# The forget gates' sums move into the prompt attention's program, running attention's first blocks load within it, and ScalarE scales the input of the output projection

## The chip, the cores and the metric

The kernel runs on one core of a Trainium2 chip. A core has TensorE (matrix products), VectorE, ScalarE and GpSimd (element-wise work), SyncE (here it issues DMAs) and 16 DMA engines. Each engine runs its own list of instructions in order and waits on semaphores that other engines or DMAs raise. In the profile they are PE, DVE, ACT, POOL and SP; PEld is TensorE's loading of weights, and a row marked ACTq or SPq is a DMA that this engine issues. The metric is the time of one execution on the device in microseconds; lower is better.

## What is computed

One step of a two-layer encoder over 1024 prompt rows of a new stream and 8 running streams of 16 rows each: 1152 rows in all, 9 tiles of 128 rows, width 1024. Layer A is an mLSTM mixer and a feed-forward block; layer B attends, with forget gates, to keys and values that are projected once. Three places of the reference matter here.

The end of the mLSTM mixer, with `h` the heads' outputs (8 heads of 128 columns):

```
h = h * lax.rsqrt(jnp.mean(h * h, axis=-1, keepdims=True) + EPS)
h = h.reshape(bsz, t, A_V_WIDTH) * g_head.astype(f32)
h = (h * jax.nn.sigmoid(o.astype(f32))).astype(xn.dtype)
return h @ w_out, c, n, m
```

The log forget gates, and their running sums in the attention of layer B (16 heads of 64 columns; keys up to the query's own position):

```
logf = jax.nn.log_sigmoid(f.astype(jnp.float32) + b_f.astype(jnp.float32)).astype(s.dtype)
...
cum = jnp.cumsum(logf_all.astype(jnp.float32), axis=1)
...
s = jnp.einsum('bqhd,bkhd->bhqk', q, k).astype(jnp.float32) * (B_HD ** -0.5)
s = s + cum_q.transpose(0, 2, 1)[..., :, None] - cum_k.transpose(0, 2, 1)[..., None, :]
```

For the prompt, the sums run over its own 1024 positions; a running stream has 512 cached positions, with cached keys, values and gates, before its 16 new ones. Log gates of both kinds are outputs.

## The kernel before

The program is a row of stages, each in a scope of its own. A scope gives out semaphores and memory, and its end clears them behind a barrier of all engines. The stages are: the input projection, mLSTM attention for the prompt and then the running streams; a chain of projections, A3 (w_out, the first feed-forward block, keys, values and gates, then queries and output gates); attention of layer B, B1; and a chain B2 (w_o, second feed-forward block). Products in float32 are made of three matmuls over a high and a low part of each operand.

**w_out.** `Linear` works through column blocks of 512; each block takes its weights in four quarters. GpSimd splits a quarter into a high part (L63) and a low part (L641). For block 0, the nine tiles of input are made on the way by `Activations` of kind "mlstm". It has two slots. ScalarE loads a tile of heads (`A_raw_b`) and one of sigmoid gates (`A_wide`; L255, L256), squares it (L277) and takes the root of the means (L279). VectorE sums the squares by head (L326), divides (L327), inverts the root (L335) and then, in `weigh`, multiplies each head's 128 columns by its inverse and the gates, eight instructions (L340). The gates are multiplied by the gain before, for the first two tiles by VectorE (L324), later by GpSimd (`scale_gates`, L246), which stands in GpSimd's list between weight quarters. TensorE transposes the tile (L381), ScalarE evicts the high part (`high`, L287), VectorE makes the low part (`low`, L350). ScalarE's list runs: `high` of tile t, loads of tile t + 2, square and root of tile t + 2. VectorE's runs: residual sum of tile t (L769), `low` of tile t + 2, then `make` (sums and `weigh`) of the tile two further. Block 1 follows on TensorE with no other need of this.

**B1** has three scopes: `fox_gates`, `fox_prompt`, `fox_running`. `fox_gates` loads the new log gates' inputs (L2252, L2254) and the cached gates (ScalarE, L2289), takes the log of the sigmoid (L1513 to L1528), sums along rows of 128 positions (a scan, L2299), adds what lies before each row (a product on TensorE, L2331) and stores the sums in two parts (L2257). The rest (L2307 to L2321) puts out the log gates and makes the cached streams' sums and a mask. SyncE waits until the sums are stored, and the scope ends.

`fox_prompt` goes through eight pairs of heads. Four operands, kx, ky, qx, qy, hold keys and queries transposed, with two extra rows each for the sums, the row maxima and ones; each has two slots. GpSimd fills kx and qx with zeros (L2504, L2505) and writes ones to extra rows of kx (L2509), then of qx (L2513). SyncE loads keys and queries of a pair (L2444, L2445), waits for GpSimd's two ones of kx, and then loads the sums into kx (L2452). A table of items orders the work around a pair: first, ahead of the loop (the list `BEFORE`), four parts of `prep` (transposes L2553, evictions L2668, low parts L2732) and the maxima of the pair (products L2568, VectorE's reductions L2740); then three parts of the next pair's `prep` (`START`); then the loop of scores (L2590), exponentials (L2684), sums of weights on GpSimd (L2498), products with v, and turning of results.

`fox_running` takes the eight running streams one after another: transposes of 512 cached keys (L2898), evictions (L2985), scores (L2920), maxima, exponentials, products with v. Keys of stream 0 are loaded earlier, during `fox_prompt` (L2710, tile `run_k`). The new keys and queries (L2857, L2858), the keys of stream 1 (L2851) and the values (L2854) are issued by SyncE as the scope begins.

## Time and profile before

| | us |
|---|---|
| median of 3 runs | 3272.67 (3268.12 to 3275.17) |
| the profiled execution | 3275.03 |
| its span on the core | 3273.4 |
| TensorE busy | 3048.2 (93%) |
| VectorE, ScalarE, GpSimd busy | 1403.6, 816.8, 1497.3 |
| w_out block 0, from the end of the mLSTM stages to the first product of block 1 | 490.90 to 609.95 |
| end of A3 to the first maximum of prompt attention | 1855.00 to 1893.20 |
| prompt attention from there | 1893.20 to 2217 |
| running attention | 2218.3 to 2360 |

The span is the profiled time of the program on the core; the execution's own time lies 1.6 us above it. Mean granted TensorE clock over the span is 0.963 of full speed. A row of a timeline gives start, duration, engine, line, operation, tile written and read, shapes, and a count where equal instructions follow each other; the idle time of the engine before it, and what ended that, stand in brackets. A busy TensorE gains from nothing that other engines do faster; its idle time, and what released it, tell where time can be had.

### The profile page before, as it was taken

What the parts mean: (1) busy time and instruction counts of PE and PEld (TensorE: products, weight loads), DVE (VectorE), ACT (ScalarE), POOL (GpSimd) and SP (SyncE); (2) the same over time, 40 slices, a digit from 0 to 9 for tenths busy, and PEclk for the clock granted to TensorE, in tenths of its full rate; (3) what the DMA queues carried; (4) which work ended last, traced back from release to release, by engine and by line L of the source; (5) the groups of instructions that cost most, each with busy time, mean ns of one, the idle gap of its engine ahead of it and who ended that gap; (6) DMA issues with size and microseconds to landing.
All of it is one profiled execution on the core that took longest, in us unless ns stands there. A gap on an engine that the chain in (4) does not pass through costs nothing. (4 is left out here: it accounts for less than half of the span.)

```text
span 3273.4 us, 41209 instructions
## 1 busy us (share of the span) xinstructions
PE 3048.2 (93%) x16234; PEld 2497.3 (76%) x16234; DVE 1403.6 (43%) x2175; ACT 816.8 (25%) x1542; POOL 1497.3 (46%) x1019
## 2 busy tenths in 40 slices
PE   7999975899999999999999789997699999999999
PEld 6787854698888888888788566665478888888887
DVE  3013537563333356664152165532347333324564
ACT  3113322232333310031111134443214223331100
POOL 4322323447777643433233046660152767765332
PEclk9999987899999999999999879998899999999999
DMA  4325445222222252222222143317542122124321
GB/s 139 102 72 152 133 137 163 96 67 94 68 70 78 72 207 82 80 61 93 83 74 84 51 111 92 88 34 274 188 169 85 61 94 81 62 76 174 116 82 58
DMA packets 223735, 335.60 MB, mean 103 GB/s; under 512 B 37509, under 2 KB 143337, under 8 KB 223545
## 3 DMA queue, kind: packets, MB, share of 16 engines
q1 hardware_dynamic: 188936, 266.11, 25.5%
q10 hardware_dynamic: 32688, 61.62, 5.2%
q0 software_dynamic: 1920, 5.24, 0.4%
q8 instruction: 131, 2.15, 0.3%
q14 instruction: 60, 0.48, 0.1%
HBM read 239.06 MB, written 85.87 MB: 99 GB/s over the span
## 5 line engine op out<-in xcount | busy, mean ns | idle before, releaser
L2498 POOL TENSOR_TENSOR fprompt_acc<-fprompt_acc,fprompt_prob 128x512 f32<-128x512 f32 (+3 forms) x160 | 152.4, 952 | 60.7 <-ACT fprompt_prob L2684 44.8
L1464 DVE TENSOR_TENSOR g_x<-B_bank,g_x 128x512 f32<-128x512 f32 x180 | 123.3, 690 | 115.0 <-PE B_bank L1257 114.9
L63 POOL TENSOR_TENSOR A_w1h<-A_raw_a,g_one 128x1024 fp32r<-128x1024 f32 (+1 forms) x33 | 74.2, 2250 | 200.8 <-PE A_bank L678 110.4
L1464 DVE TENSOR_TENSOR g_x<-A_bank,g_x 128x512 f32<-128x512 f32 x180 | 123.0, 689 | 85.4 <-PE A_bank L1257 85.4
L676 PE MATMUL A_bank<-A_w,A_xth 128*128 128x512 f32 x360 | 143.5, 399 | 1.3 <-DVE A_wide L783 1.3
L678 PE MATMUL A_bank<-A_w,A_xtl 128*128 128x512 f32 x360 | 141.9, 394 | 0.0
L677 PE MATMUL A_bank<-A_w,A_xth 128*128 128x512 f32 x360 | 141.7, 394 | 0.0
L676 PE MATMUL A_bank<-A_w1h,A_xth 128*128 128x512 f32 x360 | 141.2, 392 | 0.0
L678 PE MATMUL A_bank<-A_w1h,A_xtl 128*128 128x512 f32 x360 | 140.2, 389 | 0.0
L677 PE MATMUL A_bank<-A_w1l,A_xth 128*128 128x512 f32 x360 | 140.1, 389 | 0.0
L2684 ACT ACTIVATE fprompt_prob<-fprompt_scores 128x512 f32<-128x512 f32 (+1 forms) x192 | 88.6, 490 | 150.2 <-PE fprompt_scores L2591 79.3
L63 POOL TENSOR_TENSOR A_w<-A_raw_a,g_one 128x1024 fp32r<-128x1024 f32 (+2 forms) x25 | 49.3, 1972 | 154.5 <-DMA A_raw_a<-in_w_qg_b_dram 48.7
L2740 DVE TENSOR_REDUCE fprompt_mx<-fprompt_turn 128x1 f32<-128x512 f32 (+1 forms) x192 | 97.3, 552 | 48.6 <-PE fprompt_turn L2570 40.6
L858 PE MATMUL mprompt_gate<-g_og_w,AX_xth 128*128 128x256 f32 x288 | 89.7, 312 | 5.9 <-PEq L124 4.1
L1176 PE MATMUL B_bank<-B_xth,B_w 128*128 128x512 f32 x240 | 94.5, 394 | 0.0
L1176 PE MATMUL A_bank<-A_xth,A_w 128*128 128x512 f32 x240 | 94.5, 394 | 0.0
L1178 PE MATMUL B_bank<-B_xtl,B_w 128*128 128x512 f32 x240 | 93.5, 390 | 0.0
L1178 PE MATMUL A_bank<-A_xtl,A_w 128*128 128x512 f32 x240 | 93.5, 390 | 0.0
L1177 PE MATMUL A_bank<-A_xth,A_w 128*128 128x512 f32 x240 | 93.4, 389 | 0.0
L1177 PE MATMUL B_bank<-B_xth,B_w 128*128 128x512 f32 x240 | 93.4, 389 | 0.0
L2568 PE MATMUL fprompt_turn<-fprompt_kx,fprompt_qx 128*128 128x512 f32 (+1 forms) x192 | 71.3, 434 | 20.1 <-DVE fprompt_qy L2732 6.9
L859 PE MATMUL mprompt_gate<-g_og_w,AX_xth 128*128 128x256 f32 x288 | 82.6, 287 | 0.0
(678 smaller groups left out, 9257.9 us busy)
## 6 DMA issues: line engine op xcount, KB each, us to landing
frun_v<-in_cache_v_dram SPq DMA_DIRECT2D x8, 2048.0 KB, 8.9
A_hidden_in<-hidden SPq DMA_DIRECT2D x10, 1152.0 KB, 5.3
B_hidden_in<-hidden SPq DMA_DIRECT2D x10, 1152.0 KB, 5.4
A_raw_b<-in_w_gu_dram SPq DMA_DIRECT2D x11, 1024.0 KB, 5.1
B_raw_b<-in_w_gu_dram SPq DMA_DIRECT2D x11, 1024.0 KB, 5.1
A_raw_a<-in_w_gu_dram SPq DMA_DIRECT2D x10, 1024.0 KB, 5.1
hidden<-A_wide SPq DMA_DIRECT2D x40, 256.0 KB, 2.1
B_raw_a<-in_w_gu_dram SPq DMA_DIRECT2D x10, 1024.0 KB, 5.2
```

The lines of the kernel that those rows point to most:

```text
L63: return pool.tensor_tensor(out, in_, ones, ALU.mult)
L676: pe.matmul(bank[:, :], self.mem.xth[:, k, xs], self.wh[par][:, k], start=(k == 0), stop=False)
L677: pe.matmul(bank[:, :], self.mem.xth[:, k, xs], self.wl[par][:, k], start=False, stop=False)
L678: ins = pe.matmul(bank[:, :], self.mem.xtl[:, k, xs], self.wh[par][:, k], start=False, stop=(k == KC - 1))
L858: pe.matmul(self.to(u), self.xth[:, k, xs], self.wh[b % 2][:, k], start=(k == 0), stop=False)
L1176: pe.matmul(bank[:, :], h, self.xh[a][:, k], start=(k == 0), stop=False)
L1177: pe.matmul(bank[:, :], l, self.xh[a][:, k], start=False, stop=False)
L1178: ins = pe.matmul(bank[:, :], h, self.xl[a][:, k], start=False, stop=(k == self.HALF - 1))
L1464: dve.tensor_tensor(xs, self.mem.bank[self.Y_BANKS[u % len(self.Y_BANKS)]][:, :], xs, ALU.add).then_inc(self.added, 1)
L2498: pool.tensor_tensor(to, to, new, ALU.add).then_inc(summed, 1)
L2684: act.activation(prob[:, count % PROBS, at:CB], ps[e][:, at:CB], ACT.Exp).then_inc(exp_done, 1)
L2740: dve.tensor_reduce(mx[:, e, a // CB, qt:qt + 1], bank(j, ("max", e, n))[:, 0:b - a], axis=AX.X, op=ALU.max).then_inc(max_done, 1)
```

## The change

Three things are changed.

**The scaling in w_out.** `weigh`'s eight multiplies on VectorE are taken apart. VectorE only inverts the root (`invert`); ScalarE then multiplies each head's 128 columns by its inverse, eight copies with a scale, behind the root and ahead of what follows in its list; VectorE then makes one product of the whole tile with the gates.

```
         act.activation(self.rms[:, k], self.ss[:, k], ACT.Sqrt).then_inc(self.root_done, 1)
+        act.wait_ge(self.inverse_done, t + 1)
+        for h in range(A_H):
+            cols = slice(h * A_V, (h + 1) * A_V)
+            ins = act.activation(self.tok[:, k, cols], self.tok[:, k, cols], ACT.Copy, scale=self.rms[:, k, h:h + 1])
+        ins.then_inc(self.scaled, 1)
...
-    def weigh(self, dve, c, t):
+    def invert(self, dve, t):
...
         dve.wait_ge(self.root_done, t + 1)
-        c.link(dve.reciprocal(self.rms[:, k], self.rms[:, k]))
+        dve.reciprocal(self.rms[:, k], self.rms[:, k]).then_inc(self.inverse_done, 1)
+
+    def weigh(self, dve, t):
...
         if t >= self.SLOTS:
             dve.wait_ge(self.b_scaled, t - self.SLOTS + 1)
-        for h in range(A_H):
-            cols = slice(h * A_V, (h + 1) * A_V)
-            ins = dve.scalar_tensor_tensor(self.tok[:, k, cols], self.tok[:, k, cols], self.rms[:, k, h:h + 1], self.b_in[:, k, cols], ALU.mult, ALU.mult)
-        ins.then_inc(self.tile_made, 1)
+        dve.wait_ge(self.scaled, t + 1)
+        dve.tensor_tensor(self.tok[:, k, :], self.tok[:, k, :], self.b_in[:, k, :], ALU.mult).then_inc(self.tile_made, 1)
...
             self.mean(dve, c, 0)
-            self.weigh(dve, c, 0)
+            self.invert(dve, 0)
+            self.weigh(dve, 0)
             self.mean(dve, c, 1)
+            self.invert(dve, 1)
```

ScalarE's list in A3, from the first square on (tile 0, then tile 1, then the evictions of tile 0 and the loads of tile 2), before:

```order
L277 ACTIVATE A_tok<-A_raw_b 128x1024
L279 ACT_TABLE_LOAD
L279 ACTIVATE A_h_rms<-A_h_ss 128x8
L277 ACTIVATE A_tok<-A_raw_b 128x1024
L279 ACTIVATE A_h_rms<-A_h_ss 128x8
L287 ACTIVATE A_xth<-A_bank 128x4x128 x2
L255 DMA A_raw_b<-mlstm_h 128x1024
L256 DMA A_wide<-qkvo 128x1024
```

and now:

```order
L278 ACTIVATE A_tok<-A_raw_b 128x1024
L280 ACT_TABLE_LOAD
L280 ACTIVATE A_h_rms<-A_h_ss 128x8
L284 ACTIVATE A_raw_b<-A_raw_b,A_h_rms 128x128 x8
L278 ACTIVATE A_tok<-A_raw_b 128x1024
L280 ACTIVATE A_h_rms<-A_h_ss 128x8
L284 ACTIVATE A_raw_b<-A_raw_b,A_h_rms 128x128 x8
L293 ACTIVATE A_xth<-A_bank 128x4x128 x2
L256 DMA A_raw_b<-mlstm_h 128x1024
L257 DMA A_wide<-qkvo 128x1024
```

Eight copies stand behind each root, ahead of the evictions and of the loads of the next tile but one.

**The gates' sums.** The scope `fox_gates` becomes a class `FoxGates`, whose parts are called from the engines' programs of `fox_prompt`: loading, sums, the storing of the sums, and `rest`. Its tiles lie in memory that `fox_prompt` uses later (weights, results), its banks are those of the scores and results. Its instructions are the same as before. VectorE fills kx in place of GpSimd; ScalarE writes the ones of qx in place of GpSimd.

```
SyncE:
+                gates.load(sp)
                 load_kq(0)
+                gates.store_cum(sp)
                 wait(sp, zeroed, 2)
                 load_cum(0)
                 for j in range(B_PAIRS):
...
                     place_max(j, 1)
+                    if j == 0:
+                        gates.store_out(sp)
+                load_running(sp)
GpSimd:
-                pool.memset(f32(kx[:, :, :, :]), 0.0).then_inc(filled, 1)
+                gates.pool(pool)
                 pool.memset(f32(qx[:, :, :, :]), 0.0).then_inc(filled, 1)
...
-                for e in range(2):
-                    ones = g.one[EXTRA_2[e], :].rearrange("p (a b) -> p a b", a=1).to_broadcast((2, SLOTS, SEQ))
-                    pool.tensor_copy(qx[EXTRA_2[e], :, e, :], ones).then_inc(ones_made, 1)
-                    wait(pool, ones_made, e + 1)
TensorE:
+                    if j == 0 and bt == 0:
+                        pe.wait_ge(gates.out_copied, 2)
...
+                    if unit == 0:
+                        pe.wait_ge(gates.scanned, 2)
...
+                gates.pe(pe)
                 fill(BEFORE)
ScalarE:
+                gates.act(act)
+                act.wait_ge(filled, 2)
+                for e in range(2):
+                    ones = g.one[EXTRA_2[e], :].rearrange("p (a b) -> p a b", a=1).to_broadcast((2, SLOTS, SEQ))
+                    act.activation(qx[EXTRA_2[e], :, e, :], ones, ACT.Copy).then_inc(ones_made, 1)
                 fill(BEFORE)
VectorE:
+                dve.memset(f32(kx[:, :, :, :]), 0.0).then_inc(filled, 1)
                 dve.wait_ge(made, 4)
+                c = Chain(dve, chain_sem)
+                gates.sums(dve, c)
                 fill(BEFORE)
+                gates.rest(dve, c)
                 fill(START)
```

`gates.store_cum` waits for each part of the sums, stores it, and then waits until both are stored, as the old scope's program did at its end.

SyncE's list at the start of B1 (`out_dram` is an output; in the second row of loads, keys, and then queries), before:

```order
L2252 DMA fgates_lf<-fox_gates_prompt 128x128
L2254 DMA fgates_lf<-fox_gates_running 16x16 x8
L2257 DMA neg_cum_prompt<-fgates_halves 128x128 x2
L2259 DMA out_dram<-B_logf_out 128x8x16
L2260 DMA out_dram<-B_logf_new 16x8x16
L2248 UNCONDITIONAL_BRANCH
L2438 UNCONDITIONAL_BRANCH
L2444 DMA fprompt_kq<-out_dram 128x8x128
L2445 DMA fprompt_kq<-fox_q 128x8x128
L2452 DMA fprompt_kx<-neg_cum_prompt 2x1024 x2
L2444 DMA fprompt_kq<-out_dram 128x8x128
```

and now (`gate_late` is memory that the results take later):

```order
L2271 DMA fprompt_gate_late<-fox_gates_prompt 128x128
L2273 DMA fprompt_gate_late<-fox_gates_running 16x16 x8
L2477 DMA B_kq<-out_dram 128x8x128
L2478 DMA B_kq<-fox_q 128x8x128
L2278 DMA neg_cum_prompt<-fprompt_gate_halves 128x128 x2
L2485 DMA B_kx<-neg_cum_prompt 2x1024 x2
L2477 DMA B_kq<-out_dram 128x8x128
```

The keys and queries of the first pair now stand ahead of the storing of the sums, and no end of a scope stands between the sums and the loads that need them.

GpSimd's list at the same place, from the last selection of the gates on, before:

```order
L2283 AFFINE_SELECT fgates_wide<-fgates_wide 128x128
L2248 UNCONDITIONAL_BRANCH
L123 ISA x2
L2484 UNCONDITIONAL_BRANCH
L2504 MEMSET fprompt_kx 128x4096
L2505 MEMSET fprompt_qx 128x4096
L2509 CAST fprompt_kx<-g_one 2x2x1024 x2
L2513 CAST fprompt_qx<-g_one 2x2x1024 x2
```

and now:

```order
L2307 AFFINE_SELECT fprompt_gate_late<-fprompt_gate_late 128x128
L2556 MEMSET B_qx 128x4096
L2560 CAST B_kx<-g_one 2x2x1024 x2
L2547 COPY fprompt_acc<-fprompt_prob 128x512 x2
L2549 TENSOR_TENSOR fprompt_acc<-fprompt_acc,fprompt_prob 128x384 x2
```

One of its two fills and one pair of its ones are gone.

**The first loads of running attention.** The new keys and queries, the values of stream 0 and the keys of stream 1 are loaded at the end of SyncE's program of `fox_prompt`, into slots that the prompt no longer uses (slot 0 of kx, ky, qx, qy, and the tile of keys and queries). `fox_running` keeps its values in kx and ky, and its second slot of keys in slot 0 of qx and qy.

```
+                def load_running(sp):
+
+                    wait(sp, turned, PREP * B_PAIRS)
+                    sp.dma_start(g.new_kq[:, 0], kn_all).then_inc(g.new_loaded, 16)
+                    sp.dma_start(g.new_kq[:, 1], q_d[NT - 1]).then_inc(g.new_loaded, 16)
+                    wait(sp, scores_ready, N * (B_PAIRS - 1))
+                    for n in range(2):
+                        tiles = slice(2 * n, 2 * n + 2)
+                        sp.dma_start(g.run_halves[n][:, 0], cache_tiles(cache_v, 0)[:, tiles, :]).then_inc(g.run_v0_loaded, 16)
+                    for n in range(2):
+                        tiles = slice(2 * n, 2 * n + 2)
+                        sp.dma_start(g.run_halves[2 + n][:, 0], cache_tiles(cache_k, 1)[:, tiles, :]).then_inc(g.run_k1_loaded, 16)
```

## Rows read from the trace of the kernel before

**Rows 1.** Busy us by stretch: window, length; per engine; granted clock; DMA

```profile
core 0: us, PE busy (x) PEld busy (x) DVE busy (x) ACT busy (x) POOL busy (x), PEclk, DMA share, GB/s
490.90:609.95 119.05, 65.80 (x289) 53.69 (x289) 89.79 (x128) 21.56 (x37) 50.71 (x23) 0.76 0.46 147
...
1855.00:1893.20 38.20, 7.49 (x30) 4.94 (x28) 20.60 (x33) 8.54 (x13) 17.11 (x16) 0.57 0.28 67
```

**Rows 2.** Timeline of VectorE, w_out block 0: start, busy, line, [idle before]

```profile
504.47 1.23 DVE L324 TENSOR_TENSOR A_wide<-A_wide,A_gain 128x1024 f32<-128x1024 f32 x1 [12.79 <-DMA A_wide<-qkvo]
...
507.99 11.44 DVE L340 SCALAR_TENSOR_TENSOR A_raw_b<-A_raw_b,A_h_rms,A_wide 128x128 f32<-128x128 f32 x8
...
540.68 2.19 DVE L340 SCALAR_TENSOR_TENSOR A_raw_b<-A_raw_b,A_h_rms,A_wide 128x128 f32<-128x128 f32 x8
...
577.85 16.83 DVE L340 SCALAR_TENSOR_TENSOR A_raw_b<-A_raw_b,A_h_rms,A_wide 128x128 f32<-128x128 f32 x8
```

**Rows 3.** Timeline of GpSimd, w_out block 0

```profile
577.27 1.89 POOL L63 TENSOR_TENSOR A_w1h<-A_raw_a,g_one 128x1024 fp32r<-128x1024 f32 x1
...
592.20 2.34 POOL L641 TENSOR_TENSOR A_w1l<-A_raw_a,A_w1h 128x1024 fp32r<-128x1024 f32 x1
```

**Rows 4.** Timeline of TensorE, end of block 0 and start of block 1

```profile
596.03 1.94 PE L381 MATMUL A_bank<-g_ident,A_raw_b 128*128 128x128 f32 x8 [15.57 <-DVE A_xtl L350]
...
609.95 0.39 PE L676 MATMUL A_bank<-A_w1h,A_xth 128*128 128x512 f32 x1
```

**Rows 5.** Timeline of ScalarE, w_out block 0; ACTq rows are issued loads

```profile
507.51 0.21 ACT L279 ACTIVATE A_h_rms<-A_h_ss 128x8 f32<-128x8 f32 x1 [2.92 <-DVE A_h_ss L327]
...
562.60 0.33 ACTq L255 DMA_DIRECT2D A_raw_b<-mlstm_h  x1
...
569.80 0.21 ACT L279 ACTIVATE A_h_rms<-A_h_ss 128x8 f32<-128x8 f32 x1 [2.69 <-DVE A_h_ss L327]
...
577.37 0.21 ACT L279 ACTIVATE A_h_rms<-A_h_ss 128x8 f32<-128x8 f32 x1 [2.70 <-DVE A_h_ss L327]
```

**Rows 6.** Groups of one shape, ScalarE, 1855 to 2360: busy us, mean ns | idle before

```profile
L2684 ACT ACTIVATE fprompt_prob<-fprompt_scores 128x128 f32<-128x128 f32 x32 | 8.9, 277 | 7.3 <-PE fprompt_scores L2593 5.2
```

**Rows 7.** Timeline of VectorE, gate sums and start of prompt attention

```profile
1866.13 0.31 DVE L1519 SCALAR_TENSOR_TENSOR fgates_u<-fgates_lf 128x144 f32<-128x144 f32 x1 [102.96 <-DMA fgates_lf<-fox_gates_running]
...
1872.64 0.29 DVE L2305 TENSOR_TENSOR fgates_halves<-fgates_cum,fgates_halves 128x128 fp32r<-128x128 f32 x1
...
1876.50 0.37 DVE L2321 TENSOR_REDUCE B_mask_new<-fgates_wide 128x16 f32<-128x128 f32 x1
...
1916.14 1.39 DVE L2732 TENSOR_TENSOR fprompt_ky<-fprompt_turn,fprompt_kx 64x512 fp32r<-64x512 f32 x2 [7.96 <-ACT fprompt_kx L2668]
```

**Rows 8.** Timeline of TensorE, same stretch

```profile
1871.94 0.42 PE L2334 MATMUL fgates_new_p<-g_ident,fgates_lf 128*16 128x128 f32 x1
...
1893.20 0.44 PE L2568 MATMUL fprompt_turn<-fprompt_kx,fprompt_qx 128*128 128x128 f32 x1 [4.02 <-POOL fprompt_qx L2513]
```

**Rows 9.** Timeline of ScalarE, same stretch

```profile
1885.25 1.19 ACT L2668 ACTIVATE fprompt_kx<-fprompt_turn 64x512 fp32r<-64x512 f32 x2 [16.82 <-POOL fprompt_qx L2505]
...
1915.79 0.38 ACTq L2710 DMA_DIRECT2D B_run_k<-in_cache_k_dram  x1
1916.13 1.19 ACT L2668 ACTIVATE fprompt_qx<-fprompt_turn 64x512 fp32r<-64x512 f32 x2
```

**Rows 10.** Timeline of GpSimd, same stretch

```profile
1878.04 3.51 POOL L2504 MEMSET fprompt_kx<- 128x4096 f32 x1 [14.73 <-POOLq L124]
...
1885.21 3.83 POOL L2509 CAST fprompt_kx<-g_one 2x2048 fp32r<-2x2048 f32 x2
```

**Rows 11.** DMA issues, 1860 to 1895: count, KB each, median us to landing

```profile
fprompt_kq<-fox_q SPq DMA_DIRECT2D x2, 512.0 KB, 5.9
...
neg_cum_prompt<-fgates_halves SPq DMA_DIRECT2D x2, 64.0 KB, 1.6
```

**Rows 12.** Timeline of TensorE, first scores of running attention

```profile
2233.20 1.93 PE L2920 MATMUL frun_scores<-frun_kt,frun_qb 128*32 128x512 f32 x8 [1.99 <-DVE frun_qb L3025]
```

More of the change, by code:

```diff
@@ L228, in __init__ @@
         if kind == "mlstm":
+            self.inverse_done, self.scaled = s.sem("x_inverse"), s.sem("x_scaled")
             self.junk = s.sb("junk", [P, D]) if junk is None else junk
@@ L313, in make @@
         self.mean(dve, c, t)
-        self.weigh(dve, c, t)
+        self.invert(dve, t)
+        self.weigh(dve, t)
     def mean(self, dve, c, t):
@@ L2411, in fox_prompt @@
         neg, mrow = s.sb("neg", [P, 2, 2, NP], fp32r), s.sb("mrow", [2 * NP, 2, P])
-        rinv, o = s.sb("rinv", [P, 2, QT, 2]), s.sb("o", [P, SLOTS, NP, CPP])
+        rinv = s.sb("rinv", [P, 2, QT, 2])
+        late = s.brief("gate_late", [P, SLOTS * NP * CPP])
+        o = s.sb("o", [P, SLOTS, NP, CPP])
         (k_loaded, q_loaded, nc_loaded, turned, high_done, low_done, copied, filled, made, ones_made, zeroed, max_ready, max_done, neg_done,
@@ L2424, in fox_prompt @@
         ot = s.ps("o_turn", [P, QT, P])
+        gates = FoxGates(g, s, early, late, early_h, gates_p, gates_s, cache_logf, logf_prompt, logf_sample, ncp_d,
+                         (ot[:, :, :].rearrange("p m n -> p (m n)"), po[0][:, 0:P], po[1][:, 0:P], ps[1]))
         HOME = (slice(0, B_HD), slice(B_HD, P))
@@ L2849, in load @@
                             wait(sp, turned, (i - 1) * B_PAIRS)
-                        if not below(i, 1):
-                            sp.dma_start(k[slot][:, :, :], kc[i]).then_inc(k_loaded[slot], 16)
+                            if slot:
+                                for n in range(2):
+                                    sp.dma_start((qx, qy)[n][0], cache_tiles(cache_k, i)[:, 2 * n:2 * n + 2, :]).then_inc(k_loaded[slot], 16)
+                            else:
+                                sp.dma_start(g.run_k[:, :, :], cache_tiles(cache_k, i)).then_inc(k_loaded[slot], 16)
                         if not below(i, SLOTS):
                             wait(sp, pv_ready, (i - 1) * HALVES)
-                        sp.dma_start(v[:, slot], vc[i]).then_inc(v_loaded[slot], 16)
+                        if not below(i, 1):
+                            for n in range(2):
+                                sp.dma_start((kx, ky)[n][slot], cache_tiles(cache_v, i)[:, 2 * n:2 * n + 2, :]).then_inc(v_loaded[slot], 16)
                         sp.dma_start(vn[:, slot], vn_d[i]).then_inc(vn_loaded[slot], 16)
-                sp.dma_start(small[:, 0], kn_all).then_inc(kn_loaded, 16)
-                sp.dma_start(small[:, 1], qn_all).then_inc(qn_loaded, 16)
                 wait(sp, g.late_stored, 16 * 2)
@@ L2891, in turn_k @@
                             pe.wait_ge(g.run_k_loaded, 16)
+                        elif below(i, SLOTS):
+                            pe.wait_ge(g.run_k1_loaded, 32)
                         else:
-                            pe.wait_ge(k_loaded[slot], (i - slot) * 8 + 16 * slot)
+                            pe.wait_ge(k_loaded[slot], (i - slot) // SLOTS * (32 if slot else 16))
                     for j in range(j0, j0 + JH):
@@ L2945, in weigh @@
                     if e == 0:
-                        pe.wait_ge(v_loaded[slot], (i - slot) * 8 + 16)
+                        if below(i, 1):
+                            pe.wait_ge(g.run_v0_loaded, 32)
+                        else:
+                            pe.wait_ge(v_loaded[slot], (i - slot) // SLOTS * 32 + 32 * slot)
                         pe.wait_ge(vn_loaded[slot], (i - slot) * 8 + 16)
@@ L2950, in weigh @@
                             rows, cols = slice(32 * n, 32 * n + 32), slice((JH * e + n) * P, (JH * e + n + 1) * P)
-                            pe.matmul(po[rows, :], pt[:, e, t, rows], v[:, slot, t, cols], start=(t == 0), stop=False)
+                            pe.matmul(po[rows, :], pt[:, e, t, rows], v[slot][t][:, cols], start=(t == 0), stop=False)
                     for n in range(JH):
```

247 lines of the change are left out of this document (132 added, 115 removed).

## The prediction

> **What bounds the kernel now.** I read the table of busy time by stage first, since an average over the span hides the places the change touches: TensorE is busy 93% of the whole span, so only stretches in which it stands still can give anything. Two such stretches are in the diff's reach. In the first block of the w_out projection (490.90 to 609.95) TensorE works 65.80 of 119.05 us, at a mean granted clock of 0.76 of full speed; in the start of the second attention (1855.00 to 1893.20) 7.49 of 38.20 us, at 0.57 [rows 1]. Behind both TensorE is the bound again, so time saved there should reach the end.
>
> In the first stretch the timeline of VectorE shows the cause. The eight multiplies L340 of one tile take 2.19 us when nothing else runs, but 11.44 us for tile 0 and 16.83 for tile 8 [rows 2]. These lie beside GpSimd's weight splits; for tile 8 GpSimd's eight splits run back to back from 577.27 to 592.20 + 2.34 = 594.54, and the eight multiplies from 577.85 to 594.68 [rows 2, 3]. They alternate: each multiply waits for one whole split. TensorE stands 15.57 us before 596.03, waiting for work that VectorE has queued behind them, and begins block 1 at 609.95 [rows 4]: 15.27 us after the last multiply. Between, tiles 3 to 8 follow a loop of loads: the next load is issued as a tile's square root starts (562.60), and the next root starts 7.20 us later (569.80) [rows 5], when that tile has landed and GpSimd has scaled its gates.
>
> In the second stretch the view to read is the order of first starts on the five engines: the gate sums end at 1876.87 on VectorE [rows 7], a barrier follows, GpSimd then fills kx and qx (3.51 us for the first) and writes ones (3.83 us for the kx pair) from 1878.04 on [rows 10], and TensorE's first maximum comes at 1893.20, released by GpSimd's last ones [rows 8].
>
> **Part A, the scaling by ScalarE.** It removes 72 VectorE multiplies and adds, per tile, eight ScalarE copies with a scale, one VectorE product of 128x1024 and a handover more. Prices: ScalarE's 128x128 activations take 277 ns [rows 6], so eight are 2.2 us; a form of four times the columns takes 0.60 (1.19 for two, L2668) [rows 9], which is the upper bound (4.8 us for eight). I take 277 ns, the same tile size. The wide product costs 1.23 us, as L324 did [rows 2]. Root start to multiply start was 577.85 - 577.37 = 0.48 us [rows 2, 5]; with one handover more I estimate 0.6. A tile with free ports is then made 0.6 + 2.2 + 1.3 = 4.1 us after its root starts, where it was 0.48 + 2.19 = 2.67: 1.4 us worse. A tile beside splits waits for at most one split (2.34), on average 1.2, instead of eight. That is the point of the change: one wait in place of eight.
>
> The loop gets longer, and this is the disputed cost. The load of the next tile stands behind the root, and now behind the reciprocal and eight copies too, and behind ScalarE's two evictions L287. ScalarE issues ahead of its own work: at 562.60 it issued the load that stands behind a tile's root and two evictions as that root began [rows 5], and at 1915.79 the load that stands behind three pairs of evictions, of which the second pair began only at 1916.13 [rows 9]: four waiting. If it can run ahead without limit the loop gains 0.6 us; if it holds four pending, six of the ten must be through first, 6 x 0.28 = 1.7 us more. Tile 3's multiplies began at 540.68, its root 0.48 earlier, at 540.20; tile 8's root at 577.37: five loops of 7.43 us [rows 2, 5]; they become 8.0 to 9.7, and I take 8.9. The Trainium skill ("Advanced Engine Details and Errata", section "Engine Queue Depths") gives ScalarE a queue of 8 on this chip; by that, only two of ten would have to go first, an estimated loop of 8.6 us and about 1.5 us less in all. No row here shows more than four pending.
>
> Now the sum for block 0. Tile 0: root 507.51 [rows 5] + 0.6 + 2.2 + 1.2 + 1.3 = 512.8. Then the mean of tile 1 (1.23 + 1.2 lock, a reduction of 1.22, the small product) puts its root at about 517. The load of tile 2 goes at 518.5, its root is 7.4 us later at 525.9, and after the fourth quarter of splits and the gates of tile 3 that tile's root is at 534.7, against 540.20. This is 5.5 us ahead. Five loops of 8.9 us: 579.2. Tile 8 is made at 579.2 + 0.6 + 2.2 + 1.2 + 1.3 = 584.5, and block 1 starts 15.3 us later, at 599.8, against 609.95: **A gives 10 us** (loops of 8.0: 14.7; of 9.7: 6.2). The splits of block 1 begin when the gates of tile 8 are scaled and take 17.3 us, to about 596.5: hidden, with 3 us to spare.
>
> **Part B, the gate sums inside prompt attention.** It removes one end of a scope with its barrier, moves GpSimd's fill of kx to VectorE, its qx ones to ScalarE, and starts the key and query loads at 1865 instead of 1878.04. The first maximum needs GpSimd's kx ones, ScalarE's qx ones, the four pairs of evictions L2668, VectorE's lows and the stored and reloaded sums. Before, the evictions started at 1885.25 (after 16.82 us idle, waiting for GpSimd's fill) and the maximum came 7.95 us later [rows 8, 9]. After: ScalarE is free of the gates where that idle time began, at 1868.4; two copies of 2x2048, costed like GpSimd's 1.92 us each [rows 10], end at 1872.3. TensorE is done with the gates' last transposes at about 1872.4 [rows 8] and transposes keys at once, since these landed 5.9 us after issue [rows 11], so evictions start at 1873.3 and the first maximum at 1881.3: 11.9 us earlier. The sums are split at 1872.93 [rows 7], stored in 1.6 us [rows 11] and reloaded by about 1879, not later than the rest.
>
> Against that stands one new collision. GpSimd's kx ones (two of 1.92 us) now lie at 1867 to 1871, beside the gate sums. Each can hold up a two-input operation of VectorE as in rows 2, together at most 3.84 us. I take 1.2: **B gives 10.7 us**, between 7.9 and 11.9. VectorE's fill of kx comes before the sums. It isn't priced in the trace; at GpSimd's 3.51 us [rows 10] it ends by 1865, before the gates land at 1866.13 [rows 7]; twice that would cost 2 us. The 4.0 us of the sums' tail (from the split to 1876.87) move behind the maxima, where VectorE idles 7.96 us before 1916.14 [rows 7]; without that cover they would cost up to 4.
>
> SyncE stands in the store's wait with the load of the sums, the next keys and queries behind it; before, all of these came after GpSimd's kx ones, which end at 1889.04 [rows 10], so nothing gets later. ScalarE issues the gates' loads first as before.
>
> **Part C, the early loads of running attention.** Four 1 MB loads and the two small ones move from 2218 into the last prompt pair. The first scores of running attention wait for VectorE's qb (1.99 us), not for a load [rows 12]. So I cost it at nothing, -2 to +2: the cover is the chain of transposes and evictions of stream 0, which the early loads don't shorten.
>
> **Sum.** 10.2 + 10.7 + 0 = 20.9 us off the profiled 3275.03, 3254.1. The profiled execution lay 2.4 us above the median, so against the median of 3272.67 the forecast is 3251.7 us.
>
> **Rivals.** *One: A gives nothing.* If ScalarE issues the next load only when all eight copies and both evictions are through, the loop is 7.43 + 0.6 + 2.2 + 1.2 = 11.4 us; tile 8's root is then at 591.7, block 1 at 612.3, 2 us late. Total 2.3 - 10.7 = -8.4: 3264. For it speaks that nothing shows ten pending; against it the four of rows 9. *Two: the lock eats into B.* GpSimd's two casts hold up the sums fully, and VectorE's fill too: B gives 6 instead of 10.7, 3256.5. The Trainium skill ("SBUF — State Buffer", section "Who interferes with whom") says that a VectorE instruction with two SBUF inputs contends with a GpSimd instruction that reads SBUF, the lock being held for a whole instruction; rows 2 and 3 agree, and by it the full 3.84 us could fall due, since the casts read. *Three: slower.* ScalarE becomes the bound of block 0: copies at 0.59 us and loads only after all of them, a loop of 7.43 + 0.6 + 4.8 + 1.2 = 14.0 us. Tile 8's root is at 534.7 + 70.0 = 604.7, made 0.6 + 4.8 + 1.2 + 1.3 later at 612.6, block 1 at 627.9: 18 us lost, with B at 7.9 a total of +10, 3283. It turns the whole to a loss from a loop of about 12 us on (block 1 at 618). ScalarE's idleness there (21.56 of 119.05 us busy [rows 1]) and the 277 ns speak against it. *Four: C does what its name promises* and shortens running attention by some 4 us on top: 3247.5; the wait in rows 12 speaks against it.
>
> **How the numbers follow.** Forecast 0.60, rival one 0.15, two 0.13, three 0.05, four 0.07. What a measurement of this kernel can tell from no change is about 0.2%, 6.5 us. Faster: all of the forecast, two and four, and half of rival one, 0.87; within 0.2%: the rest of one, 0.08; slower: three, 0.05. The range reaches from 3244 (A at its best and a little of C) to 3264 (rival one).
>
> **What would show it.** In the profile after: VectorE's wide product in block 0 at 1.2 to 3.6 us per tile in place of 11.44 and 16.83; next-load issues 8 to 9.7 us apart; block 1 starting near 600; first maximum about 11 us nearer to the end of the projection. Wrong it would be if the loads are over 10.5 us apart (A gone), if the reductions of the maxima start no sooner because the sums' reload lands late, or if running attention changes by over 2 us.

## The result

The changed kernel takes 3246.14 us (median of 4 runs, 3242.33 to 3247.72) where the kernel before took 3272.52. The ratio is 0.9912 with a 95% interval of 0.9900 to 0.9924: 28.8 us, between 24.9 and 32.7. A second comparison, further down, gave 0.9914 (0.9899 to 0.9929). The forecast was 3251.7 us, a gain of 21 us, in a range from 3244 to 3264. The direction and both places are right, but the gain is larger than the sum had it: the median itself lies inside the range, while the ratio, applied to the 3272.67 us that the forecast started from, gives 3243.9, just below it.

The profiled execution took 3242.33 us, its span 3240.7. Split at points that every trace has, the two executions differ in the two stretches that the change touches, and by 2.0 us ahead of them:

| stretch, us | before | after |
|---|---|---|
| start to the first load of heads in w_out | 496.47 | 494.44 |
| first load of heads to first product of block 1 | 113.48 | 96.25 |
| from there to the first load of the gates (B1 starts) | 1250.68 | 1250.71 |
| B1's start to the first maximum (part of the next row) | 32.57 | 17.99 |
| B1's start to the first scores | 48.97 | 36.36 |
| first scores to running attention's first transposes | 308.69 | 308.19 |
| running attention | 145.64 | 145.43 |
| the rest | 909.47 | 909.32 |

17.2 us come from w_out's block 0 and 12.6 from B1's start. The 2.0 us ahead of w_out, which the change doesn't touch, are scatter: the traces below have 494.4 to 498.6 there.

The timeline of VectorE in block 0 (start, duration, engine, line, tiles, shapes) shows the one product that replaced the eight multiplies of [rows 2], for tiles 0, 3 and 8:

```profile
508.89 2.33 DVE L352 TENSOR_TENSOR A_raw_b<-A_raw_b,A_wide 128x1024 f32<-128x1024 f32 x1 [2.51 <-ACT A_raw_b L284]
...
535.96 1.23 DVE L352 TENSOR_TENSOR A_raw_b<-A_raw_b,A_wide 128x1024 f32<-128x1024 f32 x1 [2.96 <-ACT A_raw_b L284]
...
575.11 2.31 DVE L352 TENSOR_TENSOR A_raw_b<-A_raw_b,A_wide 128x1024 f32<-128x1024 f32 x1 [2.59 <-ACT A_raw_b L284]
```

Beside splits 2.33 and 2.31 us, alone 1.23: one wait of 1.1 us in place of 9.2 and 14.6. ScalarE in the loop, answering to [rows 5]:

```profile
540.69 0.21 ACT L280 ACTIVATE A_h_rms<-A_h_ss 128x8 f32<-128x8 f32 x1 [2.69 <-DVE A_h_ss L334]
541.17 0.40 ACT L284 ACTIVATE A_raw_b<-A_raw_b,A_h_rms 128x128 f32<-128x128 f32 x1 [0.27 <-DVE A_h_rms L342]
541.21 0.33 ACTq L256 DMA_DIRECT2D A_raw_b<-mlstm_h  x1
541.48 0.39 ACT L284 ACTIVATE A_raw_b<-A_raw_b,A_h_rms 128x128 f32<-128x128 f32 x1
541.57 0.45 ACTq L257 DMA_DIRECT2D A_wide<-qkvo  x1
541.77 1.85 ACT L284 ACTIVATE A_raw_b<-A_raw_b,A_h_rms 128x128 f32<-128x128 f32 x6
543.53 1.06 ACT L293 ACTIVATE A_xth<-A_bank 128x512 fp32r<-128x512 f32 x2
...
548.60 0.21 ACT L280 ACTIVATE A_h_rms<-A_h_ss 128x8 f32<-128x8 f32 x1 [2.67 <-DVE A_h_ss L334]
```

The eight copies take 2.4 us where 2.2 was costed. But the load that stands behind them in the list, and behind the evictions, goes out at 541.21, 0.04 us after the first copy has begun: nine instructions ahead of it hadn't begun. From root to root it is 7.9 us, and 7.9 on average over the five loops from tile 3 to tile 8.

TensorE at the end of block 0 (compare [rows 4]): 2.30 us idle in place of 15.57, and block 1 at 590.69.

```profile
578.77 1.17 PE L394 MATMUL A_bank<-g_ident,A_raw_b 128*128 128x128 f32 x8 [2.30 <-DVE A_xtl L361]
...
590.69 0.39 PE L689 MATMUL A_bank<-A_w1h,A_xth 128*128 128x512 f32 x1
```

The last stretch of block 0 in the table of stretches (columns as in [rows 1]; the granted clock is the number behind POOL's). Before, the last two tiles, whole and in two parts:

```profile
596.03:609.95 13.92, 13.92 (x56) 11.69 (x57) 3.12 (x5) 1.20 (x2) 0.00 (x0) 0.84 0.63 187
...
596.03:600.20 4.17, 4.17 (x14) 3.69 (x15) 2.43 (x4) 1.20 (x2) 0.00 (x0) 0.50 0.90 283
600.20:609.95 9.75, 9.75 (x43) 8.00 (x43) 0.69 (x1) 0.00 (x0) 0.00 (x0) 0.98 0.51 147
```

and after:

```profile
577.40:590.69 13.29, 11.92 (x56) 9.94 (x57) 4.40 (x8) 1.14 (x2) 12.66 (x6) 1.00 0.35 119
```

The same 56 groups of TensorE take 13.92 us at 0.84 and 11.92 at 1.00, the full 2.4 GHz. Before, after 15.57 us of idling, the clock stood at its lower level (0.50, 1.2 GHz) for the first 4.2 us; in the trace after, where TensorE had idled 2.30 us, it did not. The length of the wait alone doesn't decide that. In a second trace of the changed kernel ("changed, again" in the table below) TensorE waits 2.24 us at the same place and begins at the lower level; its clock and time from the last tile's product to block 1:

```profile
579.16 1.94 PE L394 MATMUL A_bank<-g_ident,A_raw_b 128*128 128x128 f32 x8 [2.24 <-DVE A_xtl L361]
...
577.81:592.49 14.68, 13.33 (x57) 11.27 (x57) 4.47 (x8) 1.19 (x2) 12.62 (x6) 0.88 0.35 113
```

That stretch, called the tail from here on, is 13.27 us in the first trace, 14.68 in the second and 15.27 before. What decides the clock in it stays open.

At B1's start, rows of VectorE, and then of GpSimd, ScalarE, TensorE and SyncE (compare [rows 7 to 10]). B1 begins at 1841.40.

```profile
1847.80 0.23 DVE L1534 TENSOR_SCALAR fprompt_gate_early<-fprompt_gate_early 128x144 f32<-128x144 f32 x1 [0.39 <-ACT fprompt_gate_early L1526]
1848.07 1.87 DVE L1536 SCALAR_TENSOR_TENSOR fprompt_gate_early<-fprompt_gate_early 128x144 f32<-128x144 f32 x1
...
1851.06 0.82 DVE L1539 TENSOR_TENSOR fprompt_gate_early<-fprompt_gate_early 128x144 f32<-128x144 f32 x1
...
1854.60 0.29 DVE L2328 TENSOR_TENSOR fprompt_gate_halves<-fprompt_gate_early,fprompt_gate_halves 128x128 fp32r<-128x128 f32 x1
```

```profile
1847.87 3.86 POOL L2560 CAST B_kx<-g_one 2x2048 fp32r<-2x2048 f32 x2
```

```profile
1849.42 3.84 ACT L2762 ACTIVATE B_qx<-g_one 2x2048 fp32r<-2x2048 f32 x2
1855.20 1.19 ACT L2720 ACTIVATE B_kx<-fprompt_turn 64x512 fp32r<-64x512 f32 x2 [1.94 <-PE fprompt_turn L2600]
```

```profile
1859.39 0.44 PE L2615 MATMUL fprompt_turn<-B_kx,B_qx 128*128 128x128 f32 x1 [0.34 <-DVE B_qy L2789]
...
1860.81 0.55 PE L2615 MATMUL fprompt_turn<-B_kx,B_qx 128*128 128x256 f32 x1 [0.77 <-DVE B_ky L2789]
...
1862.23 0.66 PE L2615 MATMUL fprompt_turn<-B_kx,B_qx 128*128 128x384 f32 x1 [0.76 <-DVE B_qy L2789]
```

```profile
1854.59 0.81 SPq L2278 DMA_DIRECT2D neg_cum_prompt<-fprompt_gate_halves  x2
1856.62 0.55 SPq L2485 DMA_DIRECT2D B_kx<-neg_cum_prompt  x2
```

Two steps of the sums, beside GpSimd's casts of ones, take 1.87 and 0.82 us; in the kernel before such a step took 0.31 ([rows 7]). Evictions begin 13.80 us after B1's start, the first maximum 4.19 us behind them. The next maxima wait for VectorE's low parts (0.77 and 0.76 us idle), so by the first scores 2 of the 14.6 us are given back.

### The profile page after: what moved, and what is told of

The parts are those of the page before. It is cut to its first block and busy times, and to the rows that moved or that the text cites. A ratio compares the mean times of both kernels' runs of the same rounds, so it can differ in the third digit from the quotient of the medians.

```text
span 3240.7 us, 41206 instructions
## 1 busy us (share of the span) xinstructions
PE 3044.1 (94%) x16234; PEld 2495.3 (77%) x16234; DVE 1365.8 (42%) x2113; ACT 842.4 (26%) x1616; POOL 1493.8 (46%) x1016
## 5 line engine op out<-in xcount | busy, mean ns | idle before, releaser
L2615 PE MATMUL fprompt_turn<-B_kx,B_qx 128*128 128x512 f32 (+1 forms) x192 | 71.2, 432 | 16.9 <-DVE B_qy L2789 6.9
```

## The experiments

All traces, split at the same points; first maximum and first scores are counted from B1's start. "Clock" is the mean granted clock from first scores to running attention, in parts of the full 2.4 GHz.

| kernel | ratio to before (95%), or one time | block 0, us | first maximum | first scores | prompt attention, clock |
|---|---|---|---|---|---|
| before | 1 | 113.48 | 32.57 | 48.97 | 308.69, 0.93 |
| changed | 0.9912 (0.9900 to 0.9924) | 96.25 | 17.99 | 36.36 | 308.19, 0.92 |
| a_alone | 0.9950 (0.9932 to 0.9967) | 96.45 | 33.59 | 49.62 | 304.08, 0.94 |
| no_a | 0.9972 (0.9962 to 0.9982) | 113.41 | 18.05 | 36.08 | 308.05, 0.92 |
| no_c | 0.9915 (0.9894 to 0.9935) | 97.31 | 18.00 | 36.37 | 309.94, 0.92 |
| dve_pair | 0.9911 (0.9894 to 0.9929) | 96.49 | 18.00 | 36.37 | 307.55, 0.93 |
| late_load | 3268.51 us | 117.86 | 17.96 | 36.32 | 307.20, 0.93 |
| early_load | 0.9947 (0.9928 to 0.9966) | 99.85 | 19.39 | 37.76 | 313.30, 0.91 |
| pool_fills | 3245.30 us | 95.98 | 24.62 | 43.00 | 304.39, 0.94 |
| late_casts | 3242.19 us | 95.92 | 18.56 | 35.44 | 309.30, 0.92 |
| changed, again | 0.9914 (0.9899 to 0.9929) | 96.95 | 18.05 | 36.41 | 309.90, 0.92 |
| hybrid | 0.9910 (0.9896 to 0.9924) | 93.82 | 18.78 | 35.40 | 303.99, 0.94 |

Times of one run stand beside a median of the kernel before of 3267.04 us in that comparison.

**The scaling alone.** The diff of part A on the kernel before, nothing else.

> The kernel before with the scaling of w_out alone moved to ScalarE (72 multiplies on VectorE become 72 copies on ScalarE and 9 wide products); gates, prompt attention and running attention stay as before. Theory, from the trace of the changed kernel: block 0 of w_out, counted from the first load of heads to the first product of block 1, shrinks from 113.5 to about 96.3 us, loads of heads 7.9 us apart, and the whole gains 17 us (ratio about 0.9947). Rival, the recorded sum: loops of 8.9 us, block 0 about 103 us, 10 us in all (ratio about 0.9969); what the changed kernel gained beyond that would then come from another part or from the parts together.

Block 0 takes 96.45 us, 17 less, and the ratio 0.9950 is 16.4 us (10.8 to 22.3). The theory stands; the 10 us of the recorded sum lie outside the interval.

**All but the scaling.**

```
-        self.invert(dve, t)
-        self.weigh(dve, t)
+        self.weigh(dve, c, t)
...
+        for h in range(A_H):
+            cols = slice(h * A_V, (h + 1) * A_V)
+            ins = dve.scalar_tensor_tensor(self.tok[:, k, cols], self.tok[:, k, cols], self.rms[:, k, h:h + 1], self.b_in[:, k, cols], ALU.mult, ALU.mult)
```

> The changed kernel with the scaling of w_out put back to VectorE's eight multiplies; the gates' sums inside prompt attention and the early loads stay. Theory: from the first issue of the gates' loads to the first scores 36.4 us where it was 49.0, and nothing elsewhere: 12.6 us in all (ratio about 0.9961). Rival, the recorded sum: 10.7 us (0.9967). If the two parts don't simply add, this run and the one with the scaling alone together give less or more than the 28.8 us of both.

First scores at 36.08 us, 12.9 sooner than before; the measured ratio 0.9972 is 9.2 us (5.9 to 12.4). By the traces the part gives 12.6 (the changed kernel) to 12.9 us (here); by the times that lies just beyond the edge. In this trace running attention took 149.6 us where the others have 143 to 147; why is open. By the times alone the recorded 10.7 us aren't excluded. 16.4 and 9.2 make 25.6, within the interval of the change as a whole (24.9 to 32.7), so nothing here speaks against the two parts' adding.

**The early loads undone.** The loads of `load_running` are issued at the head of SyncE's program of `fox_running`.

```
-                load_running(sp)
...
+                sp.dma_start(g.new_kq[:, 0], kn_all).then_inc(g.new_loaded, 16)
+                sp.dma_start(g.new_kq[:, 1], q_d[NT - 1]).then_inc(g.new_loaded, 16)
...
                 wait(sp, g.late_stored, 16 * 2)
```

> The changed kernel with the first loads of running attention (new keys and queries, values of stream 0, keys of stream 1) issued by SyncE as running attention begins, in the same order and to the same places, in place of the end of prompt attention. Theory: no difference to the changed kernel (within 2 us; ratio 0.9905 to 0.992), since its first scores wait for VectorE and not for a load; from the first transposes of running attention to the next stage 145 us as before. Rival, the early loads carry part of the gain: 4 us or more slower than the changed kernel (ratio 0.9925 or above), with waits for loads in the first 20 us of running attention.

0.9915 against 0.9912. From running attention's first transposes to its first scores it takes 14.93 us here, 14.83 in the changed kernel, 14.91 before. The early loads give nothing that can be seen, as forecast; in the changed kernel the first scores still wait the same 1.99 us for the same thing as in [rows 12]:

```profile
2200.78 1.94 PE L2987 MATMUL frun_scores<-B_run_qx,frun_qb 128*32 128x512 f32 x8 [1.99 <-DVE frun_qb L3095]
```

**Two wide products on VectorE in place of ScalarE's copies.**

```
+        heads = self.tok[:, k, :].rearrange(self.HV, v=A_V)
+        c.link(dve.tensor_tensor(heads, heads, spread(self.rms[:, k], A_V), ALU.mult))
         dve.tensor_tensor(self.tok[:, k, :], self.tok[:, k, :], self.b_in[:, k, :], ALU.mult).then_inc(self.tile_made, 1)
```

> The changed kernel, but the scaling is done by VectorE as two products of 128x1024 for a tile (by the inverse, spread over each head's columns, then by the gates); ScalarE has no copies. Tells whether ScalarE's help or the smaller number of instructions that wait for GpSimd's splits made the gain of block 0. Theory, fewer instructions: 1.2 us for a product alone, up to 3.6 beside splits; the loop of loads falls back from 7.85 to 7.4 us, tiles are made 2 us sooner after their root; block 1 starts 3 to 5 us sooner than in the changed kernel, 3239 to 3243 us. Rival, VectorE needed the relief: two waits for splits in place of one cost more than the loop gives, block 1 starts at the same time or up to 4 us later, 3246 to 3250 us.

Block 0 takes 96.49 us: the same gain without any help of ScalarE. What was worth 17 us is that few instructions meet the splits, whoever does the scaling. The 3 to 5 us more didn't come. The loop did fall, to 7.3 us, and the last root comes 75.5 us after the first load in place of 77.6; but the last tile's two products wait twice, 5.7 us together where two alone take 2.5, and the tail is 14.81 us: TensorE starts its last tiles at a lower clock (0.88 over that stretch, 13.46 us for the 56 groups in place of 11.92). The double wait belongs to this kernel; the lower clock is seen in the changed kernel's second trace too:

```profile
571.72 2.39 DVE L346 TENSOR_TENSOR A_raw_b<-A_raw_b,A_h_rms 128x1024 f32<-128x1024 f32 x1
574.15 3.26 DVE L347 TENSOR_TENSOR A_raw_b<-A_raw_b,A_wide 128x1024 f32<-128x1024 f32 x1
```

```profile
577.40:592.22 14.82, 13.46 (x56) 11.36 (x57) 4.48 (x8) 1.19 (x2) 12.68 (x6) 0.88 0.33 110
```

**Loads held back until the copies are done.**

```
         if t >= self.SLOTS:
             act.wait_ge(self.transposed, 2 * (t - self.SLOTS) + 2)
+            if self.kind == "mlstm":
+                act.wait_ge(self.scaled, t)
```

> The changed kernel, but ScalarE issues the loads of a tile of heads and gates only when the eight copies of the tile before are done (a wait on their semaphore ahead of the loads). Tells what the running ahead of ScalarE's issuing is worth, the disputed term of the recorded sum. Theory, the loads set the loop and are issued ahead of eight copies and two evictions: loads 10.2 to 10.5 us apart in place of 7.85 (2.4 us of copies more), six times, so block 0 takes 109 to 111 us in place of 96.3 and nearly all the gain of the scaling is gone; about 3259 us. Rival, the loop is set by something else (TensorE, or VectorE's list) and the loads have slack: spacing and block 0 stay within 1 us.

Loads are 10.2 to 10.7 us apart in the loop (one 12.1), and block 0 takes 117.86 us, 4.4 more than before. The whole gain of part A rests on ScalarE's issuing loads ahead of its copies. It costs even more than forecast: against the changed kernel's trace the five loops lose 12.7 us, but the rounds ahead of tile 3 another 6.4, and the tail, at a lower clock again, 2.5. ScalarE's rows: the load goes out when the eight copies have ended.

```profile
564.76 2.46 ACT L286 ACTIVATE A_raw_b<-A_raw_b,A_h_rms 128x128 f32<-128x128 f32 x8 [0.27 <-DVE A_h_rms L344]
567.13 0.58 ACT L295 ACTIVATE A_xth<-A_bank 128x512 fp32r<-128x512 f32 x1
567.31 0.33 ACTq L258 DMA_DIRECT2D A_raw_b<-mlstm_h  x1
```

**Loads ahead of the copies.**

```
         act.activation(self.rms[:, k], self.ss[:, k], ACT.Sqrt).then_inc(self.root_done, 1)
+        if t:
+            self.load(act, t + 1)
         act.wait_ge(self.inverse_done, t + 1)
```

> The changed kernel, but the loads of the next tile stand right behind the root, ahead of the wait for the inverse and of the copies (evictions stay behind the copies). Theory: loads come 0.5 us sooner after the root, loops of 7.4 us as in the kernel before, in place of 7.85, and the copies stay where they are; block 0 takes 93 to 94.5 us in place of 96.3; about 3242 to 3244 us, which a measurement can hardly tell from the changed kernel. Rival: the loads contend with something or the loop is bound by the chain of copies: block 0 stays at 96 us.

The rival holds: loads go out with the root (533.76), yet the next root comes 8.18 us later, and the loops behind it take 7.81, 7.80, 8.72 and 9.19 us. They are no longer held by the load: VectorE's small product (L337), which takes 0.51 to 0.65 us in the changed kernel, beside GpSimd's scaling of the gates, takes 0.17 in the first three, and the loop is VectorE's chain. ScalarE begins copying 0.86 us after the root, since it issues the two loads first (0.48 in the changed kernel); then come copies, product, residual, low part, reduction. In the fourth loop one of the two issues took 1.32 us in place of 0.45; in the fifth the small product stood 1.56 us beside the first split of block 1. Block 0 takes 3.6 us longer: the last root comes 2.0 us later, the rest is a tail at a lower clock (14.86 us).

```profile
533.76 0.33 ACTq L256 DMA_DIRECT2D A_raw_b<-mlstm_h  x1
534.12 0.45 ACTq L257 DMA_DIRECT2D A_wide<-qkvo  x1
534.62 2.46 ACT L286 ACTIVATE A_raw_b<-A_raw_b,A_h_rms 128x128 f32<-128x128 f32 x8 [0.66 <-DVE A_h_rms L345]
```

```profile
537.55 1.23 DVE L355 TENSOR_TENSOR A_raw_b<-A_raw_b,A_wide 128x1024 f32<-128x1024 f32 x1 [3.35 <-ACT A_raw_b L286]
538.69 0.68 DVE L785 TENSOR_TENSOR g_x<-A_bank,g_x 128x512 f32<-128x512 f32 x1
539.29 1.28 DVE L364 TENSOR_TENSOR A_xtl<-A_bank,A_xth 128x512 fp32r<-128x512 f32 x2
540.49 1.21 DVE L336 TENSOR_REDUCE A_h_ss<-A_tok 128x8 f32<-128x1024 f32 x1
541.73 0.17 DVE L337 TENSOR_SCALAR A_h_ss<-A_h_ss 128x8 f32<-128x8 f32 x1
```

At 7.8 us, where nothing disturbs it, this chain is as long as the changed kernel's loop, which so stands about where both limits meet. Of what else this kernel takes longer than the changed one, 1.4 us lie ahead of the first scores and 5.1 in a prompt attention of 313.3 us at a clock of 0.91, of which below. All four of its executions take 3249 to 3254 us, which block 0 alone doesn't explain; whether that clock was lower in all four one trace can't tell.

**GpSimd's fills put back.** `kx`'s fill and `qx`'s ones go to GpSimd again, behind the gates' selections.

```
                 gates.pool(pool)
+                pool.memset(f32(kx[:, :, :, :]), 0.0).then_inc(filled, 1)
                 pool.memset(f32(qx[:, :, :, :]), 0.0).then_inc(filled, 1)
...
+                    pool.tensor_copy(qx[EXTRA_2[e], :, e, :], ones).then_inc(ones_made, 1)
...
-                dve.memset(f32(kx[:, :, :, :]), 0.0).then_inc(filled, 1)
```

> The changed kernel, but GpSimd fills kx and writes the ones of qx again, as in the kernel before; the gates' sums stay inside prompt attention. Tells whether the merging or the moving of fills to other engines gave the gain there. Theory: GpSimd has nothing else to do there and starts its fills at 2.9 us after the start of the stage; its last ones are made at about 17.8 us, as the first maximum comes now (18.0), so first maximum and first scores stay within 1 us (18 and 36.4 us after the first issue): the gain is the merging. Rival: the moving matters: the first scores come 3 to 7 us later.

The rival holds: the first maximum and the first scores come 6.6 us later. GpSimd's list is not what is late, as its ones end 17.6 us after B1's start, as forecast; but it holds up VectorE's sums, which are split 6.6 us later. VectorE's rows, and GpSimd's:

```profile
1850.21 3.48 DVE L1534 TENSOR_SCALAR fprompt_gate_early<-fprompt_gate_early 128x144 f32<-128x144 f32 x1 [0.39 <-ACT fprompt_gate_early L1526]
1853.73 1.99 DVE L1536 SCALAR_TENSOR_TENSOR fprompt_gate_early<-fprompt_gate_early 128x144 f32<-128x144 f32 x1
...
1857.69 1.92 DVE L1540 TENSOR_TENSOR fprompt_gate_early<-fprompt_gate_early 128x144 f32<-128x144 f32 x1
1859.64 1.92 DVE L1541 SCALAR_TENSOR_TENSOR fprompt_gate_late<-fprompt_gate_late,fprompt_gate_early 128x144 f32<-128x144 f32 x1
```

```profile
1850.10 3.51 POOL L2557 MEMSET B_qx<- 128x4096 f32 x1
1853.67 3.83 POOL L2561 CAST B_kx<-g_one 2x2048 fp32r<-2x2048 f32 x2
1857.56 3.84 POOL L2565 CAST B_qx<-g_one 2x2048 fp32r<-2x2048 f32 x2
```

Beside a fill a product with a constant took 3.48 us (0.23 in the changed kernel), beside casts three two-input steps took 1.9 to 2.0 each. Moving the fill and the ones to VectorE and ScalarE took GpSimd out of the sums' way; half of part B's gain hangs on it, and the merging with GpSimd's list left as it was gives the other half (first scores at 43.00 in place of 48.97). No run moves the fills without the merging.

**GpSimd's last ones behind the sums.**

```
                 wait(pool, filled, 2)
+                wait(pool, gates.split, 2)
```

> The changed kernel, but GpSimd writes the ones of kx only when VectorE's sums are split, so that no GpSimd operation that reads memory lies beside the sums. Tells what the collision costs. Theory: VectorE's second step of the sums takes 0.31 us again in place of 1.87 and the fifth 0.31 in place of 0.82; the sums end 2.1 us sooner, TensorE's transposes with them; the ones are made at 15 us after the stage's start, when the sums' reload is due anyway, so the first maximum comes 1 to 2 us sooner (16 to 17 us in place of 18.0) and the first scores 0.5 to 2 us sooner (34.4 to 35.9 us). Rival: the ones of kx become the last thing that the first maximum waits for, and it comes at 18 us or later.

No step of the sums is held up, and they are split 0.9 us sooner, not 2.1: one of the two waits in the changed kernel falls into a time in which VectorE, here, waits for ScalarE's logarithm (1.13 us). The first scores come 0.9 us sooner, within the theory; the first maximum does not, and there the rival holds. GpSimd's ones end at 1859.36, SyncE reloads the sums only behind them, and the first maximum waits for the reload (18.56 us after B1's start in place of 17.99). Rows of GpSimd, SyncE and TensorE:

```profile
1855.53 3.83 POOL L2561 CAST B_kx<-g_one 2x2048 fp32r<-2x2048 f32 x2 [6.32 <-DVE fprompt_gate_halves L2328]
...
1859.44 0.55 SPq L2485 DMA_DIRECT2D B_kx<-neg_cum_prompt  x2
...
1861.37 0.45 PE L2616 MATMUL fprompt_turn<-B_kx,B_qx 128*128 128x128 f32 x1 [1.81 <-DMA B_kx<-neg_cum_prompt]
```

On the path to the first scores the collision costs 0.9 us.

**The changed kernel again, and the best parts together.** The second is the changed kernel with the line above, and with copies only for the tiles beside splits, `COPIED = (0, 1, 2, NT - 1)`; for the others VectorE makes two wide products.

> The changed kernel once more, beside the next run, for a second trace and a narrower interval. Theory: block 0 takes 96 to 97 us, first scores 36.4 us after the stage's start, everything else as before the change: a sum of 17.2 + 12.6 = 29.8 us, ratio 0.991. Rival: the first comparison was lucky and the gain is the recorded 21 us (ratio 0.9936).

> The best of the runs put together: ScalarE's copies only for the tiles beside GpSimd's splits (0, 1, 2 and the last), two wide products on VectorE for tiles 3 to 7, and GpSimd's ones of kx behind the sums. Theory: tile 3's root 38 us after the first load as in the changed kernel, five loops of 7.25 us, the last tile made 5.3 us after its root at 79.7, block 1 after 93 us in place of 96.3, first scores at 35.4 in place of 36.4: 4 us faster than the changed kernel, ratio 0.990, at the edge of what can be told. Rival: with the last tile sooner, block 1 waits for its own weights, whose eight splits then end later, and block 0 stays near 96 us.

The first gives 0.9914, so 28 us it is. In its trace block 0 gains 16.5 us, not 17.2: its last root comes 0.7 us sooner, its tail takes 1.4 us longer, at the lower clock shown above. In the second block 0 takes 93.82 us and first scores come at 35.40, close to what was expected: 3.4 us in all against the changed kernel's first trace, 4.1 against its second. Its tail is 13.25 us at a clock of 1.00, after a wait of 3.15. Its median is 3241.95 against 3244.84, its ratio 0.9910 against 0.9914: the traces show the gain where it was expected, the times can't tell the two apart.

## Why the prediction fell short

**Part A's sum: two terms mis-sized.** The start of the sum held. Tile 3's root was forecast 5.5 us ahead of the kernel before; counted from the first load it came at 38.1 us in place of 43.7. The tile's price held too, 5.3 us from the last root to the last tile made, with one wait in its product; the copies took 305 ns each where 277 was costed. The loop was taken at 8.9 us between bounds of 8.0 and 9.7 and came out at 7.9: five loops, 5 us. The step that failed is "if it holds four pending, six of the ten must be through first": four waiting was the most that the trace of before happened to show, not a limit, and the middle between a seen minimum and no limit was taken. Here nine were waiting. The Trainium skill ("Advanced Engine Details and Errata", section "Engine Queue Depths") gives a queue of 8; by it the load would have gone out behind the first two, and the trace, with the load out 0.04 us into the first, goes further. The run with the loads held back shows how much rested on this term: all of the gain.

The second is the tail. "Block 1 starts 15.3 us later" was carried over from a trace in which TensorE had stood 15.57 us and worked at a clock of 0.84 of full speed. In the profiled execution of the changed kernel the tail is 13.3 us at 1.00: 2 us that the sum had left out, and with the loop's 5 they make the 7 by which 17.2 exceeds 10.2. But these 2 us are in part luck. In the kernel's second trace the tail is 14.7 us at 0.88, and of the 6.4 us by which block 0's gain exceeds the forecast the loops and the start give 5.8 and the tail 0.6. Over all traces without the long stall the tail is 13.3 us in five, 14.7 to 14.9 in four, and 15.8 in the run with the loads held back. So the loop is the term that failed in both traces, and the tail deserved a range. The splits of block 1, given 3 us to spare, end at 590.30, 0.4 us ahead of their use, and 0.4 us ahead in the last kernel too: a still faster loop would have to wait for them.

**Part B: 12.6 where 10.7 was forecast.** The first maximum was put 7.95 us behind the first eviction, as before. This is the step that failed here: in the kernel before the maximum had waited for GpSimd's last ones ([rows 8]), not for the evictions, so 7.95 us was no cost of theirs. It came 4.2 us behind the first of them, and the evictions themselves began 13.8 us after B1's start where the sum, with its 1.2 us for the collision, has 13.9. By the first scores 2 us of the 3.8 are given back, as the maxima wait for VectorE's low parts. The collision with GpSimd's casts was allowed 1.2 us and costs 0.9. The rival that the lock eats into B names a mechanism that is there: with the fills and the ones of qx on GpSimd it costs 6.6 us. The change had moved most of it away.

The sums' tail, moved behind the maxima, runs from 1876.28 to 1880.47, and VectorE's next step waits for ScalarE until 1884.38: covered, as forecast.

**Part C: nothing, as forecast**, by the run without it. **The rivals:** rival one and rival three need loads that wait for the copies, which didn't occur. The run that forces it bears out rival one's price (block 0 117.9 us; by rival one 115.8). Rival three (131) also needs copies of 0.59 us; they took 0.30.

## What to carry to other kernels

When two engines lock each other out per instruction, count the instructions that meet, not their lengths: 8 short multiplies beside 8 long splits cost 16.8 us, one wide product 2.3. What stands behind such a stall in a trace may have been measured at the lower clock: here 15.3 us became 13.3 when the stall went, but 14.7 in another execution of the same kernel, so such a term needs both ends. A lag that is read from a trace (7.95 us here) belongs to what ended the wait, not to what stood before it in the list. Where a step's price hangs on how far an engine issues ahead, the trace gives a lower bound only, and both ends belong into the range.

## What the runs showed of the hardware that was not expected

ScalarE issued a DMA with nine instructions ahead of it in its list not yet begun (541.21 against 541.48 and later). Beside a memory fill by GpSimd VectorE's product with a constant took 3.48 us in place of 0.23; the trace of before already had that, in casts of 128x128 that took 3.5 to 3.6 us beside GpSimd's fills (1878.04 to 1885.15) and 0.2 to 0.6 in the changed kernel. TensorE, after a wait of 2.2 to 2.3 us at the same place of the same kernel, began at the full clock in one execution and at the lower level in another. And the length of prompt attention, which runs nearly the same instructions in all these kernels, goes with the clock granted in it: 303.99, 304.08 and 304.39 us at 0.94, 307.20 to 308.69 at 0.93, 308.05 to 309.94 at 0.92, 313.30 at 0.91, one trace each. The two ends, first of the kernel with the fills on GpSimd and then of the one with the early loads:

```profile
1886.76:2191.15 304.39, 277.19 (x1622) 195.56 (x1623) 151.58 (x306) 131.60 (x279) 190.37 (x213) 0.94 0.36 97
```

```profile
1884.13:2197.43 313.30, 286.26 (x1622) 200.06 (x1623) 152.25 (x306) 131.78 (x279) 190.29 (x213) 0.91 0.34 94
```

9 us of scatter lie in this stage alone, over the work's own differences; what sets the clock there stays open. It is why 3 us of block 0 can be read from a trace and not from the times.
